# Layer 0's streamed weights: one fp32 matmul per tile in place of three on high and low copies

## The chip, the cores and the metric

One Trainium2 chip, all eight cores, one launch. The metric is the device time of the slowest core in microseconds. Each core has TensorE (PE in the profile; its weight loads are PEld), VectorE (DVE), ScalarE (ACT), GpSimd (POOL) and SyncE (SP, which here only issues DMAs).

## What is computed

Two layers of a decoder with weights of their own, over 256 prompt tokens and 8 sample sequences of one token:

```python
h  = rms_norm(x, g_mix);  z = h @ w_in
# A: GLU -> causal depthwise conv, width 31 -> layer norm -> swish -> @ w_conv_out
# B: retention q/k/v, 4 heads -> group norm -> * silu(rg) -> @ w_ret_out
# C: latent attention: c_q @ w_uq; keys and values from c_kv @ w_uk, @ w_uv; -> @ w_mla_out
x = x + (sig(gA)*yA + sig(gB)*yB + sig(gC)*yC) @ w_out
hf = rms_norm(x, g_ffn)
x = x + (silu(hf @ w_gate) * (hf @ w_up)) @ w_down
x = x + sig(rms_norm(x, g_ple) @ w_ple_gate) * (p[l] @ w_ple_proj)
```

All is float32, D = 1024, the feed-forward width 2816.

## The kernel before

In layer 0 (`wide_layer`) every core computes all 256 prompt tokens and one sample of its own: T = 258 columns, channels on the partitions. Layer 1 (`narrow_layer`) does that only for keys and values, the rest for its own 33 rows.

The weights come as a stream of blocks of 128x1024 floats (512 KB, eight tiles of 128x128), in the order of their use. SP loads block n into `w_raw[n % 8]` (`load_to`, L507), as soon as TensorE has begun block n-7 (`w_begun`). ScalarE makes of it a high copy `w_hi` in float32r, five buffers (`cut_to`, L1307), and GpSimd the low copy `w_lo` = `w_raw` - `w_hi`, in place over `w_raw` (L589). Some blocks of layer 1 are marked otherwise in `KIND` ("D": VectorE makes the low copy, "W": the block is multiplied whole). In layer 0 all 165 blocks are "P", GpSimd's.

The moving operand is split in the same way, ScalarE making the high part and VectorE the low one: `h_hi`/`h_lo` of the normed x (`split_x`), `s_hi`/`s_lo` of the convolution's output, of the retention's, of the attention's and of `mix`, `a_hi`/`a_lo` of the feed-forward activations, `qa_*`, `p_*`. A product of a tile is three matmuls into one bank (`three`, L601 to L603): high by high, high by low, low by high.

A chunk is one output tile of 128 x 258: the contraction's tiles (eight, in conv_out and mla_out 4, in uq 3, in ffn_out 22, in ple_proj 2) accumulate in one of four banks, and VectorE takes it from there, `take` (L1909, times `rstd`) or a sum, and so frees the bank. Stages of layer 0 in order, with blocks: glu 8, qk 8, v 8, rg 8, gate_a 8, conv_out 4, gate_b 8, ret_out 8, kvq 6, uq 3, gate_c 8, mla_out 4, w_out 8, ffn_in 44, ffn_out 22, ple_gate 8, ple_proj 2; 1320 tiles, of which uq's 24 are 96 wide.

Everything is ordered by hand in the text of each engine's program, with semaphores. VectorE weaves the 124 taps of the depthwise convolution (L1925, `taps`) between the takes of qk, v, rg and gate_a; behind them come the layer norm's sums (L693), retention on TensorE and ScalarE, and conv_out. In ffn_in each pair of chunks passes through ScalarE's sigmoid (three activations), then two products on VectorE (L2194, L2197) and the split of the result. After the mixing product L1945 and the adds to x (L1956, L2213) x is normed anew.

Of the kernel before, what the change touches and what calls it, by code (L numbers as in the profile page):

```python
# [70 lines left out]
KIND = ["P"] * B0[LAST]["q_a"]  # L71
# [69 lines left out]
def build(nc, x_in, p_in, stream, uk_in, uv_in, ukt_in, vec_in, tab_in, otab_in, p_own_in, cache_in, pages_in, state_in, conv_in,  # L141
          y_out, ckv_out, kpe_out, ret_prompt_out, ret_sample_out, conv_prompt_out, conv_sample_out):
    ctx = ExitStack()
    with ctx:
# [38 lines left out]
        rstd = place("rstd", [T])  # L183
        rsb = place("rsb", [2, T])
# [18 lines left out]
        s_lo = place("s_lo", [KT, T], F32R)  # L203
        off_u = top[0]

        a_hi = at_offset("a_hi", FT * T, off_g, F32R, [FT, T])
        a_bytes = -(-FT * T * 4 // 32) * 32
        a_lo = at_offset("a_lo", FT * T, off_g + a_bytes, F32R, [FT, T])
        p_raw = at_offset("p_raw", 2 * T, off_g + 2 * a_bytes, F32, [2, T])
        p_hi = at_offset("p_hi", 2 * T, off_s, F32R, [2, T])  # L210
        p_lo = at_offset("p_lo", 2 * T, off_s + 4 * T * 4, F32R, [2, T])
# [34 lines left out]
        qa_hi = at_offset("qa_hi", 3 * T, off_s, F32R, [3, T])  # L246
        qa_lo = at_offset("qa_lo", 3 * T, off_s + 4 * T * 4, F32R, [3, T])
# [5 lines left out]
        cv_hi, cv_lo = s_hi, s_lo  # L253
# [93 lines left out]
        h_low = Sem("h_low", 3 * KT)  # L347
# [27 lines left out]
        conv_high = Sem("conv_high")  # L375
        conv_split = Sem("conv_split")
# [19 lines left out]
        gn_high = Sem("gn_high", HR)  # L396
        gn_low = Sem("gn_low", HR)
# [4 lines left out]
        qa_low = Sem("qa_low")  # L402
# [173 lines left out]
        def _(pool):  # L576
# [17 lines left out]
        def _(pe):  # L594
# [50 lines left out]
            def wide_layer(l):  # L645
                B, C = B0[l], C0[l]

                def stream_chunk(stage, m, kt, rhs, wait_k=None):
                    t0 = m * kt
                    chunk(C[stage] + m, [(B[stage] + (t0 + k) // 8, (t0 + k) % 8 * P) for k in range(kt)], rhs, wait_k=wait_k)  # L650
# [5 lines left out]
                h = (h_hi, h_lo)  # L656
                s_ = (s_hi, s_lo)

                def h_there(w):
                    return lambda k: pe.wait_ge(h_low.s, h_low.at(l, w * KT + k + 1))  # L660
# [83 lines left out]
                pe.wait_ge(conv_split.s, conv_split.at(l, 1))  # L744
                for m in range(KT):
                    stream_chunk("conv_out", m, CT, (cv_hi, cv_lo))
# [14 lines left out]
                pe.wait_ge(gn_low.s, gn_low.at(l, HR))  # L761
                chunks("ret_out", range(8), s_)


                for m in range(6):
                    chunk(C["kvq"] + m, [(B["kvq"] + m, k * P) for k in range(KT)], h)
# [6 lines left out]
                def uq_chunk(hd):  # L773
                    g = min(hd // 3, 2)
                    chunk(C["uq"] + hd, [(B["uq"] + g, ((hd - 3 * g) * 3 + k) * QK) for k in range(3)], (qa_hi, qa_lo), M=QK)

                pe.wait_ge(qa_low.s, qa_low.at(l, 1))
# [93 lines left out]
                pe.wait_ge(mla_split.s, mla_split.at(l, 1))  # L871
# [7 lines left out]
                for m in range(KT):  # L879
                    stream_chunk("ffn_out", m, FT, (a_hi, a_lo), (lambda k: pe.wait_ge(ffn_low.s, ffn_low.at(l, k + 1))) if m == 0 else None)  # L880
# [4 lines left out]
                pe.wait_ge(p_low.s, p_low.at(l, 1))  # L885
                for m in range(KT):
                    stream_chunk("ple_proj", m, 2, (p_hi, p_lo))
# [88 lines left out]
            def narrow_layer(l):  # L976
# [81 lines left out]
                wide_chunks("k", range(2), lambda k: pe.wait_ge(h_low.s, h_low.at(l, k + 1)))  # L1058
# [244 lines left out]
        def _(act):  # L1303
# [50 lines left out]
            def wide_layer(l):  # L1354
                B, C = B0[l], C0[l]

                def split_x(w, gain, there):
                    for k in range(KT):
                        there(k)
                        copy(h_hi[:, k, :], xT[:, k, :], scale=col(l, gain, k)).then_inc(h_high.s, 1)  # L1360
# [68 lines left out]
                act.wait_ge(conv_act.s, conv_act.at(l, 1))  # L1429
                copy(cv_hi[:, 0:CT, :], yconv[:, :, :]).then_inc(conv_high.s, 1)  # L1430
# [29 lines left out]
                gn_hi(0)  # L1460
                gn_square(3)
                gn_rt(2)
                gn_hi(1)
# [3 lines left out]
                gn_hi(2)  # L1467
                gn_hi(3)
# [3 lines left out]
                for m in range(5):  # L1472
# [4 lines left out]
                    if m < 3:  # L1477
                        ins = copy(qa_hi[:, m, :], z, scale=col(l, "g_qa", m))
# [75 lines left out]
                act.wait_ge(uvs_copied.s, uvs_copied.at(l, 1))  # L1554
                copy(s_hi[:, 4:8, :], oM[:, :, :]).then_inc(mla_high.s, 1)
# [1335 lines left out]
```

## Time and profile before

| | us |
|---|---|
| median of 3 runs | 1260.18 (1257.92 to 1262.57) |
| profiled execution, span of the slowest core | 1243.2 |
| spans of the eight cores | 1232.0 to 1243.2 |
| first matmul of layer 1 | 780.50 |

The median is 17.0 us above the profiled span. Of a page: the busy time of an engine says how long it had an instruction in work, and matmuls overlap each other; "idle before" names what ended the wait. A matmul's duration is longer than the distance to the next one, so its pace is read from the starts. GpSimd's low copies are 692.2 us of the whole program, ScalarE's high copies 306.6 us.

### The profile page before, as it was taken

The numbers are of one execution on the slowest core, as the hardware profiler recorded it, in microseconds if no ns is written. First come the engines' busy times: TensorE is split into PE (matmuls) and PEld (weight loads), VectorE is DVE, ScalarE is ACT, GpSimd is POOL, SyncE is SP. The second block draws the span as 40 slices with busy tenths as digits, with TensorE's granted clock in tenths as the row PEclk, the third lists the DMA queues.
The fourth block names the chain that finished last, engine by engine and source line by source line (L and its number), as shares of the span: only waits on it lengthen the run. The fifth ranks groups of instructions, "written<-read, shape, count | busy, mean of one in ns | idle before, by whom it ended". The sixth has DMA issues, their size and how long they took to land.

```text
span 1243.2 us, 16222 instructions; the slowest of 8 cores (1232.0 to 1243.2 us)
## 1 busy us (share of the span) xinstructions
PE 1004.6 (81%) x6269; PEld 814.6 (66%) x6269; DVE 747.2 (60%) x1040; ACT 603.0 (49%) x1120; POOL 694.4 (56%) x287
## 2 busy tenths in 40 slices
PE   3967765899878799898898998788887798679865
PEld 3966754789855689898888998675444493322232
DVE  4798699354464454477777014944885665636674
ACT  3622335356455555544554547335567345335554
POOL 3764335049610026757777977357884516747576
PEclk9978897899977899899999999799788788789977
DMA  8743330255410014564444574337784406479873
GB/s 288 229 142 102 104 101 18 68 161 182 151 44 1 1 52 162 160 212 158 158 155 160 172 225 153 102 120 244 230 234 136 135 1 204 150 244 323 297 239 121
DMA packets 55957, 190.64 MB, mean 153 GB/s; under 512 B 8390, under 2 KB 11782, under 8 KB 55240
## 3 DMA queue, kind: packets, MB, share of 16 engines
q1 hardware_dynamic: 52808, 183.00, 46.2%
q0 software_dynamic: 288, 4.72, 1.2%
q10 hardware_dynamic: 2784, 1.89, 0.5%
q8 instruction: 50, 0.82, 0.3%
q14 instruction: 27, 0.22, 0.1%
HBM read 186.51 MB, written 3.07 MB: 152 GB/s over the span
## 4 chain that ended last, share of the span: by engine, by line
PE 35%; DVE 23%; ACT 11%; issue 5%; DMA 4%; POOL 2%; ACTq 0%; DVEq 0%
PE bank L601 7%; PE bank L602 7%; PE bank L603 7%; DVE zt L2197 4%; DMA w_raw<-in_stream 4%; ACT w_hi L1307 4%; DVE zt L2194 3%; PE bank L1024 2%; PE bank L1009 2%; POOL w_lo L589 2%; PE bank L1010 2%; DVE x_sel L2376 1%; ACT et L1315 1%; PE bank L958 1%; DVE zl L2323 1%
## 5 line engine op out<-in xcount | busy, mean ns | idle before, releaser
L589 POOL TENSOR_TENSOR w_lo<-w_raw,w_hi 128x1024 fp32r<-128x1024 f32 x281 | 692.2, 2485 | 528.7 <-ACT w_hi L1307 528.3
L1307 ACT ACTIVATE w_hi<-w_raw 128x1024 fp32r<-128x1024 f32 x295 | 306.6, 1051 | 218.0 <-DMA w_raw<-in_stream 110.9
L601 PE MATMUL bank<-h_hi,w_hi 128*128 128x258 f32 x1032 | 307.6, 298 | 69.0 <-DVE zt L1909 24.7
L602 PE MATMUL bank<-h_lo,w_hi 128*128 128x258 f32 x1032 | 300.4, 291 | 0.0
L603 PE MATMUL bank<-h_hi,w_lo 128*128 128x258 f32 x1032 | 299.3, 290 | 0.0
L601 PEld LDWEIGHTS bank<-h_hi,w_hi 128*128 128x128 f32 x1032 | 203.9, 198 | 77.4 <-issue 37.2
L602 PEld LDWEIGHTS bank<-h_lo,w_hi 128*128 128x128 f32 x1032 | 205.1, 199 | 0.2
L603 PEld LDWEIGHTS bank<-h_hi,w_lo 128*128 128x128 f32 x1032 | 204.7, 198 | 0.0
L1925 DVE SCALAR_TENSOR_TENSOR yconv<-u_ext,vecs,yconv 128x256 f32<-128x256 f32 x124 | 107.1, 913 | 0.6
L1909 DVE TENSOR_TENSOR zt<-bank,rstd 128x258 f32<-128x258 f32 x108 | 42.7, 417 | 62.6 <-PE bank L603 57.4
L1009 PE MATMUL bank<-w_hi,h_halves 128*97 128x512 f32 (+1 forms) x113 | 54.3, 481 | 16.7 <-DVE h_halves L2348 10.0
L601 PE MATMUL bank<-s_hi,w_hi 128*128 128x258 f32 x192 | 57.0, 297 | 5.2 <-DVE s_lo L2177 5.2
L1024 PE MATMUL bank<-w_raw,h_full 128*33 128x512 f32 (+1 forms) x124 | 59.0, 613 | 0.0
L602 PE MATMUL bank<-s_lo,w_hi 128*128 128x258 f32 x192 | 56.4, 294 | 0.0
L603 PE MATMUL bank<-s_hi,w_lo 128*128 128x258 f32 x192 | 56.3, 293 | 0.0
L2197 DVE TENSOR_TENSOR zt<-zt 128x258 f32<-128x258 f32 x22 | 55.0, 2498 | 0.8
L2194 DVE TENSOR_TENSOR zt<-zt,et 128x258 f32<-128x258 f32 x22 | 33.1, 1503 | 36.1 <-ACT et L1317 36.1
L1009 PEld LDWEIGHTS bank<-w_hi,h_halves 128*97 128x97 f32 (+1 forms) x113 | 21.3, 188 | 48.3 <-issue 16.4
L601 PE MATMUL bank<-a_hi,w_hi 128*128 128x258 f32 x176 | 50.3, 286 | 2.9 <-DVE a_lo L2185 1.7
L1313 ACT ACTIVATE et<-zt 128x258 f32<-128x258 f32 x66 | 27.1, 411 | 50.3 <-DVE zt L1909 50.1
L1009 PE MATMUL bank<-w_hi,a_halves 128*97 128x512 f32 (+1 forms) x76 | 36.4, 478 | 18.4 <-DVE w_lo L2313 7.2
L602 PE MATMUL bank<-a_lo,w_hi 128*128 128x258 f32 x176 | 49.8, 283 | 0.0
(441 smaller groups left out, 1916.5 us busy)
## 6 DMA issues: line engine op xcount, KB each, us to landing
w_raw<-in_stream SPq DMA_DIRECT2D x331, 512.0 KB, 4.4
tab<-in_tab SPq DMA_DIRECT2D x1, 1734.0 KB, 23.1
xT<-in_x SPq DMA_DIRECT2D x1, 1032.0 KB, 5.2
uk<-in_uk SPq DMA_DIRECT2D x2, 512.0 KB, 7.5
uv<-in_uv SPq DMA_DIRECT2D x2, 512.0 KB, 9.2
out_ret_p<-ret_stage ACTq DMA_DIRECT2D x2, 512.0 KB, 6.8
uk_t<-in_ukt SPq DMA_DIRECT2D x2, 512.0 KB, 7.3
out_ckv_o<-ckvT ACTq DMA_DIRECT2D x2, 258.0 KB, 4.2
```

Of the source, the lines that this page charges most:

```text
L589: pool.tensor_tensor(w_lo[n % RAW][:, :], w_raw[n % RAW][:, :], w_hi[SPLIT_NO[n] % HIGH][:, :].bitcast(F32), ALU.subtract)\
L601: a = mm(out, w[0], rhs[0], start=first, stop=False)
L602: mm(out, w[0], rhs[1], start=False, stop=False)
L603: return a, mm(out, w[1], rhs[0], start=False, stop=last)
L1009: a = mm(out[0:64 + rows, :], st.both(k, rows), w[0], start=first, stop=False)
L1024: a = ins = mm(out[0:rows, :], st.whole(k + s, rows), w_raw[n % RAW][:, cols], start=False, stop=False)
L1307: return A(out, in_, ACT.Copy, **kw)
L1313: A(tmp, z, ACT.Exp, scale=-1.0).then_inc(act_step.s, asteps.one())
L1909: tt(zt[:, m % 4, :], bank[c % 4][:, 0:T], rstd[:, :], ALU.mult).then_inc(chunk_free.s, 1)
L1925: stt(yconv[:, ct, 0:TP], u_ext[:, ct, w:w + TP], col(l, "w_dw", ct * 32 + w), yconv[:, ct, 0:TP], ALU.mult, ALU.add)\
L2194: tt(zt[:, g % 4, :], zt[:, g % 4, :], et[:, g % 4, :], ALU.mult).then_inc(dve_step.s, steps.one())
L2197: tt(zt[:, g % 4, :], zt[:, g % 4, :], zt[:, up % 4, :], ALU.mult).then_inc(ffn_a.s, 1)
```

## The change

In layer 0 the streamed blocks are all "W": no high and low copies are made of them, and TensorE multiplies `w_raw` with an unsplit moving operand in one float32 matmul (`whole_chunk`). The splits of the moving operands go too, and their buffers hold the float32 value (`h_all`, `s_all`, `a_all`, `qa_all`; `oT`, `oM`, `mix` and `p_raw` are used as they are). TensorE now waits for the block's landing (`w_loaded`) and for the producer of the operand. SP's program is unchanged. On GpSimd the second gather of the cache stands right behind the first, with its wait. Layer 1 is as before.

```diff
-KIND = ["P"] * B0[LAST]["q_a"]
+KIND = ["W"] * B0[LAST]["k"] + ["P"] * (B0[LAST]["q_a"] - B0[LAST]["k"])
...
             gather(0)
+            pool.wait_ge(t_lat.s, t_lat.at(0, 1))
+            gather(1)
             for n in POOL_LOWS:
-                if n == B0[0]["ffn_in"]:
-
-                    pool.wait_ge(t_lat.s, t_lat.at(0, 1))
-                    gather(1)
                 pool.wait_ge(w_high.s, SPLIT_NO[n] + 1)
...
+            def whole_chunk(c, run, rhs, M=P, wait_k=None):
+
+                if c >= 4:
+                    pe.wait_ge(chunk_free.s, c - 3)
+                out = bank[c % 4][0:M, 0:T]
+                for k, (n, a) in enumerate(run):
+                    if a == 0:
+                        pe.wait_ge(w_loaded[n % RAW].s, (n // RAW + 1) * DMA)
+                    if wait_k is not None:
+                        wait_k(k)
+                    ins = mm(out, w_raw[n % RAW][:, a:a + M], rhs[:, k, :], start=k == 0, stop=k == len(run) - 1)
+                    if a == 0:
+                        ins.then_inc(w_begun.s, 1)
+                ins.then_inc(chunk_ready.s, 1)
...
-                pe.wait_ge(gn_low.s, gn_low.at(l, HR))
-                chunks("ret_out", range(8), s_)
+                pe.wait_ge(gn_y.s, gn_y.at(l, HR))
+                chunks("ret_out", range(8), oT)
...
-                    stream_chunk("mla_out", m, 4, (s_hi[:, 4:8, :], s_lo[:, 4:8, :]))
-                chunks("w_out", range(8), s_, lambda k: pe.wait_ge(mix_low.s, mix_low.at(l, k + 1)))
+                    stream_chunk("mla_out", m, 4, oM)
+                chunks("w_out", range(8), mix, lambda k: pe.wait_ge(mix_done.s, mix_done.at(l, k + 1)))
...
-                        copy(h_hi[:, k, :], xT[:, k, :], scale=col(l, gain, k)).then_inc(h_high.s, 1)
+                        copy(h_all[:, k, :], xT[:, k, :], scale=col(l, gain, k)).then_inc(h_high.s, 1)
...
-                act.wait_ge(conv_act.s, conv_act.at(l, 1))
-                copy(cv_hi[:, 0:CT, :], yconv[:, :, :]).then_inc(conv_high.s, 1)
...
-                for k in range(KT):
-                    cut_to(B["mla_out"] + k // 2 + 1 + AHEAD)
-                    act.wait_ge(mix_done.s, mix_done.at(l, k + 1 if k < 4 else KT))
-                    copy(s_hi[:, k, :], mix[:, k, :]).then_inc(mix_high.s, 1)
...
-                def split_x(w, gain):
-                    for k in range(KT):
-                        v.wait_ge(h_high.s, h_high.at(l, w * KT + k + 1))
-                        stt(h_lo[:, k, :], xT[:, k, :], col(l, gain, k), h_hi[:, k, :].bitcast(F32), ALU.mult, ALU.subtract)\
-                            .then_inc(h_low.s, 1)
+                def norm_x(w):
                     add_squares(l, w)
...
-                    if f:
-                        low(f - 1)
                     sigmoid_there("ffn_in", f)
...
-                    tt(zt[:, g % 4, :], zt[:, g % 4, :], zt[:, up % 4, :], ALU.mult).then_inc(ffn_a.s, 1)
-                low(FT - 1)
+                    tt(a_all[:, f, :], zt[:, g % 4, :], zt[:, up % 4, :], ALU.mult).then_inc(ffn_a.s, 1)
```

On TensorE the program begins with the chunks of glu. In a row's names, `w_raw_52` to `w_raw_59` are the eight buffers of a block, `w_hi_68` on and `w_lo_60` on its copies. Before:

```order
L601 MATMUL bank<-h_hi,w_hi_68 128x258
L602 MATMUL bank<-h_lo,w_hi_68 128x258
L603 MATMUL bank<-h_hi,w_lo_60 128x258
L601 MATMUL bank<-h_hi,w_hi_68 128x258
L602 MATMUL bank<-h_lo,w_hi_68 128x258
```

And now:

```order
L624 MATMUL bank<-h_all,w_raw_52 128x258 x8
L624 MATMUL bank<-h_all,w_raw_53 128x258 x8
L632 MATMUL bank<-et,tab 128x258
L624 MATMUL bank<-h_all,w_raw_54 128x258 x8
L624 MATMUL bank<-h_all,w_raw_55 128x258 x8
```

Three instructions per tile became one; the token sums (L632) keep their place behind the second chunk.

On VectorE, two pairs of chunks of ffn_in, before:

```order
L1909 TENSOR_TENSOR zt<-bank,rstd 128x258 x2
L2185 TENSOR_TENSOR a_lo<-zt,a_hi 128x258
L2194 TENSOR_TENSOR zt<-zt,et 128x258
L2197 TENSOR_TENSOR zt<-zt 128x258
L1909 TENSOR_TENSOR zt<-bank,rstd 128x258 x2
```

And now:

```order
L1880 TENSOR_TENSOR zt<-bank,rstd 128x258 x2
L2146 TENSOR_TENSOR zt<-zt,et 128x258
L2149 TENSOR_TENSOR a_all<-zt 128x258
L1880 TENSOR_TENSOR zt<-bank,rstd 128x258 x2
L2146 TENSOR_TENSOR zt<-zt,et 128x258
```

The low part of the activations (L2185) is gone, and the second product writes where the matmul reads.

## Rows read from the trace of the kernel before

**Rows 1.** The page, part 1: busy us (share of the span) and instructions.

```profile
PE 1004.6 (81%) x6269; PEld 814.6 (66%) x6269; DVE 747.2 (60%) x1040; ACT 603.0 (49%) x1120; POOL 694.4 (56%) x287
```

**Rows 2.** The page, part 5: groups; count | busy us, mean ns | idle before.

```profile
L589 POOL TENSOR_TENSOR w_lo<-w_raw,w_hi 128x1024 fp32r<-128x1024 f32 x281 | 692.2, 2485 | 528.7 <-ACT w_hi L1307 528.3
...
L601 PE MATMUL bank<-h_hi,w_hi 128*128 128x258 f32 x1032 | 307.6, 298 | 69.0 <-DVE zt L1909 24.7
...
L1909 DVE TENSOR_TENSOR zt<-bank,rstd 128x258 f32<-128x258 f32 x108 | 42.7, 417 | 62.6 <-PE bank L603 57.4
```

**Rows 3.** Timeline of TensorE: start us, us, instruction, [idle before <-releaser].

```profile
16.30 0.55 PE L601 MATMUL bank<-h_hi,w_hi 128*128 128x258 f32 x1 [16.30 <-DVE h_lo L1900]
...
48.51 0.28 PE L601 MATMUL bank<-h_hi,w_hi 128*128 128x258 f32 x1
...
129.50 0.66 PE L676 MATMUL bank<-tab,zt 128*128 128x128 f32 x2 [5.38 <-DVE zt L1909]
...
215.78 0.80 PE L693 MATMUL bank<-yconv,tab 128*128 128x258 f32 x1 [13.28 <-DVE yconv L2016]
...
243.71 0.56 PE L601 MATMUL bank<-s_hi,w_hi 128*128 128x258 f32 x1
...
333.22 0.47 PE L601 MATMUL bank<-qa_hi,w_hi 128*96 128x258 f32 x1
...
451.72 0.39 PE L601 MATMUL bank<-h_hi,w_hi 128*128 128x258 f32 x1 [0.82 <-ACT scores L1307]
...
500.24 0.55 PE L601 MATMUL bank<-s_hi,w_hi 128*128 128x258 f32 x1 [3.72 <-DVE s_lo L2177]
...
506.85 0.39 PE L601 MATMUL bank<-s_hi,w_hi 128*128 128x258 f32 x1 [1.49 <-DVE s_lo L2177]
...
529.87 0.36 PE L601 MATMUL bank<-h_hi,w_hi 128*128 128x258 f32 x1 [2.24 <-DVE h_lo L1900]
...
674.70 0.36 PE L601 MATMUL bank<-a_hi,w_hi 128*128 128x258 f32 x1 [0.65 <-issue]
...
742.54 0.36 PE L601 MATMUL bank<-h_hi,w_hi 128*128 128x258 f32 x1 [1.20 <-DVE h_lo L1900]
...
766.30 0.28 PE L601 MATMUL bank<-p_hi,w_hi 128*128 128x258 f32 x1
...
780.50 0.55 PE L601 MATMUL bank<-h_hi,w_hi 128*128 128x258 f32 x1 [2.49 <-DVE h_lo L2361]
```

**Rows 4.** Windows: busy us (count) of PE, PEld, DVE, ACT, POOL; granted clock, DMA, GB/s.

```profile
270.00:300.00 30.00, 30.00 (x252) 30.00 (x252) 11.82 (x19) 21.63 (x37) 24.05 (x11) 1.00 0.57 180
690.00:720.00 30.00, 30.00 (x251) 30.00 (x250) 1.71 (x4) 14.25 (x19) 28.81 (x14) 1.00 0.57 181
```

**Rows 5.** Timeline of VectorE and GpSimd, in gate_a and in ffn_in.

```profile
185.88 1.79 DVE L1925 SCALAR_TENSOR_TENSOR yconv<-u_ext,vecs,yconv 128x256 f32<-128x256 f32 x4
...
187.92 5.93 DVE L1925 SCALAR_TENSOR_TENSOR yconv<-u_ext,vecs,yconv 128x256 f32<-128x256 f32 x4
...
188.35 5.22 POOL L589 TENSOR_TENSOR w_lo<-w_raw,w_hi 128x1024 fp32r<-128x1024 f32 x2 [5.17 <-ACT w_hi L1307]
...
541.14 2.50 DVE L2197 TENSOR_TENSOR zt<-zt 128x258 f32<-128x258 f32 x1
```

**Rows 6.** Timeline of TensorE: its fp32 products in both layers.

```profile
257.95 3.65 PE L753 MATMUL bank<-oT,tab 128*128 128x258 f32 x16
261.44 1.91 PE L758 MATMUL bank<-et,tab 128*128 128x258 f32 x8
...
1086.04 1.90 PE L1024 MATMUL bank<-w_raw,a_full 128*33 128x512 f32 x4
1087.87 0.47 PE L1009 MATMUL bank<-w_hi,a_halves 128*97 128x512 f32 x1
```

**Rows 7.** Timeline of ScalarE at the start.

```profile
12.38 1.06 ACT L1307 ACTIVATE w_hi<-w_raw 128x1024 fp32r<-128x1024 f32 x1 [10.36 <-DMA w_raw<-in_stream]
```

**Rows 8.** Timeline of VectorE in ple_proj.

```profile
768.85 2.11 DVE L2213 TENSOR_TENSOR xT<-xT,zt 128x258 f32<-128x258 f32 x1
```

More of the change, by code:

```diff
@@ L183, in build @@
         rstd = place("rstd", [T])
+        h_all = at_offset("h_all", KT * T, names["h_hi"][0], F32, [KT, T])
         rsb = place("rsb", [2, T])
@@ L649, in stream_chunk @@
                     t0 = m * kt
-                    chunk(C[stage] + m, [(B[stage] + (t0 + k) // 8, (t0 + k) % 8 * P) for k in range(kt)], rhs, wait_k=wait_k)
+                    whole_chunk(C[stage] + m, [(B[stage] + (t0 + k) // 8, (t0 + k) % 8 * P) for k in range(kt)], rhs, wait_k=wait_k)
                 def chunks(stage, ms, rhs, wait_k=None):
@@ L760, in wide_layer @@
                 chunks("gate_b", range(8), h)
-                pe.wait_ge(gn_low.s, gn_low.at(l, HR))
-                chunks("ret_out", range(8), s_)
+                pe.wait_ge(gn_y.s, gn_y.at(l, HR))
+                chunks("ret_out", range(8), oT)
                 for m in range(6):
-                    chunk(C["kvq"] + m, [(B["kvq"] + m, k * P) for k in range(KT)], h)
+                    whole_chunk(C["kvq"] + m, [(B["kvq"] + m, k * P) for k in range(KT)], h)
                 pe.wait_ge(kvq_act.s, kvq_act.at(l, 3))
@@ L774, in uq_chunk @@
                     g = min(hd // 3, 2)
-                    chunk(C["uq"] + hd, [(B["uq"] + g, ((hd - 3 * g) * 3 + k) * QK) for k in range(3)], (qa_hi, qa_lo), M=QK)
-                pe.wait_ge(qa_low.s, qa_low.at(l, 1))
+                    whole_chunk(C["uq"] + hd, [(B["uq"] + g, ((hd - 3 * g) * 3 + k) * QK) for k in range(3)], qa_all, M=QK)
                 uq_chunk(0)
@@ L884, in wide_layer @@
                 chunks("ple_gate", range(2, 8), h)
-                pe.wait_ge(p_low.s, p_low.at(l, 1))
+                pe.wait_ge(p_loaded.s, p_loaded.at(l, DMA))
                 for m in range(KT):
-                    stream_chunk("ple_proj", m, 2, (p_hi, p_lo))
+                    stream_chunk("ple_proj", m, 2, p_raw)
             def sample_query(l):
@@ L1477, in wide_layer @@
                     if m < 3:
-                        ins = copy(qa_hi[:, m, :], z, scale=col(l, "g_qa", m))
+                        ins = copy(qa_all[:, m, :], z, scale=col(l, "g_qa", m))
                     ins.then_inc(kvq_act.s, 1)
@@ L2084, in wide_layer @@
                     kvq(m)
-                for m in range(3):
-                    v.wait_ge(kvq_act.s, kvq_act.at(l, m + 1))
-                    ins = stt(qa_lo[:, m, :], zt[:, m, :], col(l, "g_qa", m), qa_hi[:, m, :].bitcast(F32), ALU.mult, ALU.subtract)
-                ins.then_inc(qa_low.s, 1)
-                v.wait_ge(qa_low.s, qa_low.at(l, 1))
+                v.wait_ge(kvq_act.s, kvq_act.at(l, 3))
                 kvq(4)
@@ L2174, in wide_layer @@
                 gated_sum("mla_out", mix_done)
-                for k in range(KT):
-                    v.wait_ge(mix_high.s, mix_high.at(l, k + 1))
-                    tt(s_lo[:, k, :], mix[:, k, :], s_hi[:, k, :].bitcast(F32), ALU.subtract).then_inc(mix_low.s, 1)
                 add_to_x("w_out")
-                split_x(1, "g_ffn")
-                def low(f):
-                    v.wait_ge(ffn_high.s, ffn_high.at(l, f + 1))
-                    tt(a_lo[:, f, :], zt[:, 2 * f % 4, :], a_hi[:, f, :].bitcast(F32), ALU.subtract).then_inc(ffn_low.s, 1)
+                norm_x(1)
                 for f in range(FT):
```

69 lines of the change are left out of this document (15 added, 54 removed).

## Prediction, made blind

> **What bounds the kernel now.** I read the page's engine line first [rows 1]: TensorE is busy for 1004.6 of 1243.2 us, GpSimd for 694.4, VectorE for 747.2. No engine is at its limit all the time, so the bound has to be found stretch by stretch. The groups of the page [rows 2] tell what the streamed weights cost: each 128x1024 block gets a low copy on GpSimd (2485 ns) from a high copy on ScalarE, and each 128x128 tile three matmuls. Layer 0 has 165 blocks with 1320 tiles; 24 of them, the 96-wide ones of uq, sit in a chain of head norms that TensorE doesn't set, so I count 1296.
>
> Then I cut layer 0 by the first matmul of each stage [rows 3] and asked what each stretch waits for. Three kinds appear. Where TensorE is never idle, 30.00 of 30.00 us, it makes 252 and 251 matmuls in 30 us at a granted clock of 1.00 [rows 4]: 0.119 us each, 0.358 us for a tile of three. Those are gate_b to kvq, gate_c, ffn_out, ple_gate. In ffn_in VectorE is as slow as TensorE. From qk to the layer norm of the convolution VectorE is the bound: 256 dense tiles would take 256 x 0.358 = 91.6 us, and the stretch from 48.51 to 215.78 lasts 167.3, with 13.28 us of idleness just before 215.78 that a VectorE write ends [rows 3].
>
> Why VectorE is slow there is the second thing to see [rows 5]. Four convolution taps took 1.79 us when GpSimd was idle and 5.93 us from 187.92 on, while GpSimd made two low copies from 188.35 to 193.57. In ffn_in a 258-column product of two SBUF tiles, some 0.42 us if it costs what the reads of PSUM of its size do (417 ns, [rows 2]), took 2.50 us. VectorE's ops with two SBUF inputs stand still while GpSimd subtracts.
>
> **The change, part by part.** (a) *The product.* Three matmuls at 0.119 become one fp32 matmul, which the trace records as two MATMUL rows. The nearest rows are the fp32 sums of ones over 258 columns with 128x128 weights [rows 6]: 16 records from 257.95 to the next line's first at 261.44, so 0.218 us each, 0.436 us a tile. That is 0.078 us more than 0.358. The other fp32 row is the whole-weight product of layer 1, 512 columns: four records from 1086.04 to 1087.87, 0.4575 each; scaled to 258 columns 0.231, or 0.461 a tile, with the switch from one kind of matmul to the other in it. From below, a record could cost what a matmul of the same columns costs now, 0.119, or 0.238 a tile and a large gain, but the row of 0.218 excludes that: it has the same columns and the same 128x128 weights, loaded once per record. I take its 0.436, allow 0.430 to 0.442 as its own range (a hundredth either way in 16 records, a wait per block), and keep 0.461 as the far end.
>
> The Trainium skill (FP8 and Floating Point Precision, TensorE Precision Notes) says that true FP32 takes four passes through the array. Four passes at this kernel's 0.119 per pass would be 0.478 a tile, and the sum below would come out 54 us higher; the row with 0.436 speaks for passes that cost less than a pass of the three does now.
>
> (b) *What goes.* In layer 0 all GpSimd subtractions go (165 of the 281 of [rows 2]), 165 high copies on ScalarE at 1.06 us [rows 7], and the splits of every moving operand on ScalarE and VectorE. In layer 1 all stays; its first four blocks are still cut during ple_proj. Beside TensorE the freed time is worth nothing by itself. It counts where a stretch waits for it.
>
> (c) *The queues.* SP's loads keep their order and their condition (block n is fetched when block n-7 has begun), so 512 KB per 3.5 us are wanted, 150 GB/s, where the dense rows move 180 [rows 4]. The second cache gather on GpSimd stands behind one wait and nothing is queued behind it but layer 1's subtractions. A matmul now waits for the weight's landing and not for two copies after it. Weights still arrive seven blocks ahead.
>
> The sum, stretch by stretch, between the starts of [rows 3], before against after:
> Start to qk (48.51). ScalarE makes a weight copy of 1.06 us before its first x copy, and VectorE's split holds the first matmul until 16.30. After the change the first weight's landing, 12.38, sets it [rows 7]. One chunk at low clock (8 x 0.87 = 7.0), one at 3.5, token sums 0.4, six at 3.49: 12.4 + 31.8 = 44.2. Gain 4.3.
> qk to the layer norm (167.3). VectorE needs per chunk one PSUM read (417 ns, [rows 2]) and four taps (1.79, [rows 5]), 2.2 us; in rg six taps, a read and a product, 3.5: level with TensorE's 8 x 0.436 = 3.49, for eight chunks, before 2.2 again in gate_a. So TensorE becomes the bound: 256 x 0.436 = 111.6; three turns of v and k, 1.3 each (the row at 129.50 has 0.66 for about a quarter of one, 2.6, at the low clock after 5.38 of idleness [rows 3]; half of it with the array busy just before), plus some 3.8 of waits for VectorE and ScalarE around them; 1.8 for the last take, two taps and one add. 121.1, gain 46.2.
> Layer norm and retention (27.9). A chain of small steps between ScalarE, VectorE and TensorE, none on GpSimd. Its first sums run at low clock after those 13.28 us. Gain 1.5.
> conv_out to uq (89.5): 208 tiles, TensorE's own. Loss 208 x 0.078 = 16.2.
> uq and attention (118.5): small steps, GpSimd idle for most of it. Gain 1.
> gate_c, mla_out, w_out (78.2): 160 tiles, loss 12.5. The waits for the split of mix, 3.72 and 1.49, and of x, 2.24, go [rows 3], since a chunk needs only its last of eight tiles late. Net loss 5.0.
> ffn_in (144.8): 352 x 0.436 = 153.5 and 0.4 for the sums. VectorE's blocked products [rows 5] fall to some 0.42, so it needs under 2.5 us per pair of chunks, behind TensorE's 6.98. Loss 9.1.
> ffn_out (67.8): 176 x 0.436 = 76.7. Loss 8.9.
> ple_gate (23.8): 64 tiles and the sums, 28.3. Loss 4.5.
> ple_proj (14.2): VectorE's adds of 2.11 us [rows 8] are held by the low copies of layer 1's first blocks, which stay. Gain 1.
> Gains 4.3 + 46.2 + 1.5 + 1 + 1 = 54.0; losses 16.2 + 5.0 + 9.1 + 8.9 + 4.5 = 43.7. Net 10.3 us faster: span 1243.2 - 10.3 = 1232.9. The median of the runs is 17.0 above the profiled span, which I keep: 1249.9, so **1250**.
>
> **Rivals.** *Fresh weights aren't hidden under fp32 passes.* The three matmuls take 0.119 although their columns run through faster than that, so each may be paced by its load; if an fp32 record pays the same way, a tile costs between 0.461 [rows 6] and 0.478, a loss of another 32 to 54 us: 1282 to 1304. This is the one that ends slower; it decides from 0.444 a tile on (10.3 us over 1296 tiles), only 0.008 above my value. For it: the sums of [rows 6] load the same ones each time. Against it: loads there are still recorded once per matmul. 12%.
> *The clock gives way.* The array now streams nearly without a gap for 150 us at a time. At 1.00 today with all 30.00 us busy [rows 4]; each hundredth less would cost 5.7 us of 565, so 0.98 eats the gain, and 0.90 gives 1313. The trace has no such level in a dense stretch. 8%. The Trainium skill (TensorE: Matmul & The Clock Gate, The HAM clock gate) tells of a peak-current limit at 13/16 once three cores of a die run dense matmuls, which would make it about 1380; the dense rows at 1.00 on a program of eight cores speak against it.
> *The blocked VectorE ops have another cause*, and taps stay slow: the 46.2 aren't won, some 1296. The rows beside each other leave little room. 4%.
> *More is won*: ScalarE without copies shortens the chains of attention and uq and ple_proj's tail by 10 to 15: 1237. 6%.
>
> **How the numbers follow.** Forecast 70%, with its own range 1238 to 1264 (tile 0.430 to 0.442, waits in qk to gate_a 5 us either way). The threshold of a half per cent, about what a measurement of this kernel can tell from no change, lies at 1253.9 and 1266.5. Of the forecast's 70 I give 46 to below, 21 to within, 3 to above. Faster 0.46 + 0.06 = 0.52; within 0.21 and a little of the first rival, 0.22; slower 0.26. The range leaves out the clock, the slow taps and the upper half of the first rival, and what is under 1234: 1234 to 1286.
>
> **What would show it.** The streamed product's records start 0.218 us apart (0.23 would be the first rival); granted clock 1.00 over ffn_in; taps at 0.48 us throughout; the layer norm's first sum at about 165 with under 3 us of idleness before it; ffn_in about 154 us long and ffn_out 77; the first matmul at 12.4; layer 1 beginning some 10 us earlier than 780.50 and then as long as before. The prediction is wrong if a tile isn't within 0.006 of 0.436 or if qk to gate_a still waits for VectorE.

## The result: 1280 us, slower by 1.6%, and the profile after

The changed kernel takes 1280.31 us (median of 4 runs, 1277.87 to 1297.54) against 1260.31 (4 runs, 1257.92 to 1262.57) of the kernel before: a ratio of 1.016, 95% interval 1.0134 to 1.0186. Medians here and below are of all runs; a ratio with an interval leaves out the slow runs, in which one die ran longer at a lower clock. The prediction was 1250, within 1234 to 1286. The forecast sign was wrong. That the time lies in the range is luck: the range reached up for a rival that the traces refute, and left out the one that happened.

The page of the profiled execution, with TensorE, VectorE and GpSimd to be set beside [rows 1], and the groups that answer to [rows 2] and [rows 5]:

```profile
PE 1126.4 (88%) x4949; PEld 847.5 (66%) x4949; DVE 543.8 (42%) x976; ACT 428.2 (33%) x918; POOL 293.0 (23%) x122
...
L624 PE MATMUL bank<-h_all,w_raw 128*128 128x258 f32 x1824 | 443.5, 410 | 15.5 <-DMA w_raw<-in_stream 14.7
...
L571 POOL TENSOR_TENSOR w_lo<-w_raw,w_hi 128x1024 fp32r<-128x1024 f32 x116 | 290.8, 2528 | 535.3 <-ACT w_hi L1302 535.3
...
L1896 DVE SCALAR_TENSOR_TENSOR yconv<-u_ext,vecs,yconv 128x256 f32<-128x256 f32 x124 | 53.1, 478 | 0.6
```

The convolution's taps on the page of the kernel before:

```profile
L1925 DVE SCALAR_TENSOR_TENSOR yconv<-u_ext,vecs,yconv 128x256 f32<-128x256 f32 x124 | 107.1, 913 | 0.6
```

The freed engines are freed as expected: GpSimd 694.4 to 293.0 us, VectorE 747.2 to 543.8, and a tap costs 478 ns on the mean for 913. TensorE, with 1320 fewer instructions, is busy for 121.8 us more. Its timeline on core 0, to be set beside [rows 3]:

```profile
10.95 1.63 PE L624 MATMUL bank<-h_all,w_raw 128*128 128x258 f32 x3 [10.95 <-DMA w_raw<-in_stream]
...
32.22 1.20 PE L624 MATMUL bank<-h_all,w_raw 128*128 128x258 f32 x2 [3.75 <-DMA w_raw<-in_stream]
...
178.09 1.14 PE L689 MATMUL bank<-yconv,tab 128*128 128x258 f32 x4 [1.70 <-DVE yconv L1987]
...
202.88 1.64 PE L624 MATMUL bank<-s_all,w_raw 128*128 128x258 f32 x3
...
310.96 0.38 PE L624 MATMUL bank<-qa_all,w_raw 128*96 128x258 f32 x1
...
424.58 0.48 PE L624 MATMUL bank<-h_all,w_raw 128*128 128x258 f32 x1 [0.82 <-ACT scores L1302]
...
509.79 1.47 PE L624 MATMUL bank<-h_all,w_raw 128*128 128x258 f32 x6
...
685.05 1.25 PE L624 MATMUL bank<-a_all,w_raw 128*128 128x258 f32 x5
...
764.45 0.82 PE L624 MATMUL bank<-h_all,w_raw 128*128 128x258 f32 x3
...
796.65 1.76 PE L624 MATMUL bank<-p_raw,w_raw 128*128 128x258 f32 x6
...
809.41 0.36 PE L583 MATMUL bank<-h_hi,w_hi 128*128 128x258 f32 x1 [3.01 <-DVE h_lo L2310]
```

The layer norm's sum no longer waits 13.28 us for VectorE but 1.70. But ffn_in lasts from 509.79 to 685.05, 175.3 us where the sum had 153.9, and nothing is waited for in it. Its windows on core 0 (columns as in [rows 4], the granted clock behind the five engines):

```profile
510.00:685.00 175.00, 175.00 (x706) 148.71 (x705) 37.22 (x90) 29.26 (x70) 0.00 (x0) 0.87 0.44 132
...
557.00:572.00 15.00, 15.00 (x58) 12.63 (x57) 3.23 (x8) 2.28 (x6) 0.00 (x0) 0.81 0.42 120
574.00:579.00 5.00, 5.00 (x24) 4.34 (x24) 1.62 (x4) 0.78 (x2) 0.00 (x0) 1.00 0.38 105
688.00:718.00 30.00, 30.00 (x140) 26.05 (x139) 1.28 (x3) 2.45 (x6) 0.00 (x0) 1.00 0.47 150
```

The granted clock comes down to 0.81, between the two levels, 1.00 (2.4 GHz) and 0.50 (1.2 GHz), of the profile shown before, and goes back to 1.00 again and again, with the array busy without a gap. At 1.00 there are 140 matmuls in 30 us, 0.214 us each; at 0.81, 58 in 15 us, 0.259. Read from the starts of neighbouring records the medians are 0.217 and 0.265 us, a ratio of 1.22 (1.00 / 0.81 is 1.23). The clock records of core 0 add up to 283 us at 0.81, all of it in layer 0, those of the other seven cores to 223 to 288 us; those of the profile shown before have none.

### The profile page after: what moved, and what is told of

Its sections match the earlier page's. It is cut to its first block, busy times and chain, and to the rows that moved or that the text cites. A ratio compares the mean times of both kernels' runs of the same rounds, so it can differ in the third digit from the quotient of the medians.

```text
span 1280.0 us, 12986 instructions; the slowest of 8 cores (1255.3 to 1280.0 us)
## 1 busy us (share of the span) xinstructions
PE 1126.4 (88%) x4949; PEld 847.5 (66%) x4949; DVE 543.8 (42%) x976; ACT 428.2 (33%) x918; POOL 293.0 (23%) x122
## 3 DMA queue, kind: packets, MB, share of 16 engines
q1 hardware_dynamic: 52808, 183.00, 46.5%
## 4 chain that ended last, share of the span: by engine, by line
PE 57%; DVE 12%; ACT 5%; DMA 5%; issue 3%; POOL 2%; ACTq 0%; DVEq 0%
PE bank L624 36%; DMA w_raw<-in_stream 5%; PE bank L1019 3%; POOL w_lo L571 2%; PE bank L1004 2%; PE bank L584 2%; PE bank L583 2%; PE bank L585 2%; PE bank L1005 2%; ACT w_hi L1302 1%; DVE x_sel L2325 1%; PE bank L953 1%; PE bank L894 1%; DVE zl L2272 1%; PE bank L904 1%
## 5 line engine op out<-in xcount | busy, mean ns | idle before, releaser
L624 PE MATMUL bank<-h_all,w_raw 128*128 128x258 f32 x1824 | 443.5, 410 | 15.5 <-DMA w_raw<-in_stream 14.7
L624 PEld LDWEIGHTS bank<-h_all,w_raw 128*128 128x128 f32 x1824 | 374.8, 206 | 80.2 <-issue 15.1
L571 POOL TENSOR_TENSOR w_lo<-w_raw,w_hi 128x1024 fp32r<-128x1024 f32 x116 | 290.8, 2528 | 535.3 <-ACT w_hi L1302 535.3
L1302 ACT ACTIVATE w_hi<-w_raw 128x1024 fp32r<-128x1024 f32 x130 | 134.3, 1052 | 132.9 <-DMA w_raw<-in_stream 83.5
L624 PE MATMUL bank<-a_all,w_raw 128*128 128x258 f32 x352 | 79.6, 390 | 0.0
L624 PEld LDWEIGHTS bank<-a_all,w_raw 128*128 128x128 f32 x352 | 68.5, 195 | 10.9
L1896 DVE SCALAR_TENSOR_TENSOR yconv<-u_ext,vecs,yconv 128x256 f32<-128x256 f32 x124 | 53.1, 478 | 0.6
L1005 PE MATMUL bank<-w_lo,h_halves 128*33 128x512 f32 (+1 forms) x113 | 49.6, 439 | 0.0
L1019 PEld LDWEIGHTS bank<-w_raw,h_full 128*33 128x33 f32 (+1 forms) x124 | 13.2, 120 | 41.0 <-issue 41.0
L583 PE MATMUL bank<-h_hi,w_hi 128*128 128x258 f32 x120 | 35.7, 298 | 4.5 <-DVE h_lo L2310 3.0
L583 PE MATMUL bank<-uk_hi,ct_hi 128*128 128x256 f32 (+1 forms) x128 | 39.1, 305 | 0.0
```

Of the source, the lines that this page charges most:

```text
L583: a = mm(out, w[0], rhs[0], start=first, stop=False)
L624: ins = mm(out, w_raw[n % RAW][:, a:a + M], rhs[:, k, :], start=k == 0, stop=k == len(run) - 1)
L1005: return a, mm(out[0:rows, :], st.high(k, rows), w[1], start=False, stop=False)
L1019: a = ins = mm(out[0:rows, :], st.whole(k + s, rows), w_raw[n % RAW][:, cols], start=False, stop=False)
L1302: return A(out, in_, ACT.Copy, **kw)
L1896: stt(yconv[:, ct, 0:TP], u_ext[:, ct, w:w + TP], col(l, "w_dw", ct * 32 + w), yconv[:, ct, 0:TP], ALU.mult, ALU.add)\
```

## Experiments

"Cut" is short for a granted clock of 0.81 below. Beside the two kernels' own results three sets of four kernels ran, each set on a chip of its own and with runs of the kernel before beside it: 1262.85, 1254.21 and 1265.25 us at the median. The zeros on some cores, the zeros in ffn_in, the first mixed kernel and the early loads belong to the first set, the mixed kernel with the early loads, the kernel before with zeros, the changed one with zeros once more and the kernel before's last profile to the third, the rest to the second.

**Mixed kernel.** From the kernel before; whole fp32 products only where VectorE was the bound and in conv_out, x split afterwards for the three matmuls of the rest.

```diff
-KIND = ["P"] * B0[LAST]["q_a"]
+KIND = ["W"] * B0[0]["gate_b"] + ["P"] * (B0[LAST]["q_a"] - B0[0]["gate_b"])
...
-                chunks("qk", range(8), h)
+                chunks("qk", range(8), h_all)
...
+                act.wait_ge(chunk_ready.s, C["gate_a"] + KT)
+                for k in range(KT):
+                    copy(h_hi[:, k, :], xT[:, k, :], scale=col(l, "g_mix", k)).then_inc(h_high.s, 1)
                 cut_to(B["gate_b"] + AHEAD)
```

> Whole fp32 products only in glu to gate_a and conv_out of layer 0, where VectorE and GpSimd held TensorE; from gate_b on the three matmuls on high and low copies as before. h is split after gate_a while conv_out runs. Theory (the relief of VectorE is real, the loss comes from the dense fp32 stretches behind it, where the granted clock falls to 0.81 for 15 us at a time): conv_out starts at about 203 as in the changed kernel, against 243.71 before, and all behind it lasts as long as before, so about 1260 - 38 = 1222. Rival (fp32 products lose everywhere and the early gain needs the whole of layer 0 unsplit): above 1250.

Measured: 1235.87 us at the median of 4 runs (1218.95 to 1280.49) against 1262.85. The expected 1222 came in two of the four runs (1218.95 and 1220.17); the other two (1251.58 and 1280.49) had lower clocks. In the profiled execution the cores ranged from 1185.5 to 1218.4. Two of them in the three-matmul part, core 0 in ret_out and then core 4 in gate_b:

```profile
245.00:260.00 15.00, 15.00 (x128) 15.00 (x127) 10.25 (x11) 5.39 (x6) 15.00 (x7) 1.00 0.57 187
...
245.00:260.00 15.00, 15.00 (x115) 15.00 (x114) 1.72 (x5) 12.86 (x25) 14.45 (x7) 0.81 0.49 174
```

So a stretch of three-matmul products is cut as well; the cut isn't a property of fp32 matmuls. And it costs these less: 128 to 115 in 15 us, 0.117 to 0.130 us, 11% more time for each, where an fp32 record needs 22% more.

**Zeros in ffn_in alone.** The changed kernel with layer 0's feed-forward input scaled by zero (its feed-forward product is left out in value).

```diff
-                        copy(h_all[:, k, :], xT[:, k, :], scale=col(l, gain, k)).then_inc(h_high.s, 1)
+                        copy(h_all[:, k, :], xT[:, k, :], scale=0.0 if w == 1 else col(l, gain, k)).then_inc(h_high.s, 1)
```

> The changed kernel with the moving operand of ffn_in written as zeros (scale 0.0 in the copy ahead of it); the activations behind it and so the moving operand of ffn_out are zero too. Same instructions, same waits. Leaves out layer 0's feed-forward product. Theory (the clock is cut for the current that the array draws): granted clock 1.00 in ffn_in and ffn_out, ffn_in 154 us in place of 175, records 217 ns apart, 1280 - 24 = about 1256. Rival (the clock is cut for how many columns the array streams, or the instruction rate): 0.81 episodes as before, 175 us, 1280.

Measured: 1258.98 and 1379.72 us. In the profiled one no core was cut inside ffn_in, but cores 2 to 5 were from 115 to 280 us and some in layer 1. Since other kernels of this set went through ffn_in with full data and uncut, this one tells little by itself.

**Zeros on some cores.** The changed kernel with an all-zero weight stream on cores 2, 3 and 7, whose products are left out in value.

```diff
+    still = {"stream": np.zeros_like(same["stream"])}
+
...
-        both = {**same, **{n: np.ascontiguousarray(a) for n, a in of_core(c).items()}}
+        both = {**same, **(still if c in (2, 3, 7) else {}), **{n: np.ascontiguousarray(a) for n, a in of_core(c).items()}}
```

> The changed kernel with a stream of zero weights on cores 2, 3 and 7, so that cores 0 and 1 of die 0 and cores 4, 5 and 6 of die 1 work with real weights. The streamed products of the three cores are left out. Theory (the limit is a die's, and goes by the sum of its cores' load): die 0 with two loaded cores keeps 1.00 in ffn_in on all four, 154 us; die 1 with three has fewer 0.81 episodes than with four, 154 to 169 us. Rival (each core's own load, or the chip's): cores 0 and 1 show 0.87 as before and the idle-fed ones 1.00, or all are alike.

Measured: 1286.07 us, one run. Span and mean clock by core:

```profile
core 0: 1284.3 us, clock 0.866
core 1: 1282.6 us, clock 0.861
core 2: 1218.9 us, clock 0.922
core 3: 1223.0 us, clock 0.924
core 4: 1259.2 us, clock 0.877
core 5: 1255.5 us, clock 0.884
core 6: 1216.9 us, clock 0.925
core 7: 1224.7 us, clock 0.922
```

Cores 0 and 1 were cut for 406 and 410 us, the zero-fed cores of the same die not at all; the cut isn't common to a die. In every profile that shows it, it came over cores 0 and 1, 2 and 3, 4 and 5, 6 and 7 by pairs, the long stretches with starts within some microseconds and a few short ones on one core alone. Core 6, with full data beside a zero-fed core 7, wasn't cut; as full pairs also escape at times, one run doesn't show why.

**All eight first blocks loaded ahead of the constant table.** The changed kernel, for the wait of 3.75 us for a weight at 32.22.

```diff
-            load_to(4)
+            load_to(RAW)
```

> The changed kernel with all first eight weight blocks loaded ahead of the 1734 KB table, in place of four. Theory (in glu the matmuls wait for blocks that queue behind the table, 3.75 us at 32 and more in small pieces): qk starts 3 to 5 us earlier than 49.76 and the time falls by that, 1276. Rival (glu's time is lost to the clock at 0.81 and 0.5 alone): qk starts at the same time, 1280.

Measured: 1284.75 us at the median of 6 runs, 1227.42 to 1287.14. In the profiled execution cores 0 to 3 were never cut and took 1210.8 to 1221.8 us, cores 4 to 7 were cut for 261 to 271 us and took 1251.0 to 1258.2. qk began at 41.3 on core 0 and at 41.3 to 43.5 on all eight; on uncut cores without this edit (the changed kernel again and its zero runs, below) it begins at 44.7 to 48.9. The wait was worth 4 to 5 us and doesn't explain the 20: even so the median is 21.9 above the kernel before beside it. One run, 1227.42, had no core below a mean clock of 0.917. It multiplied full data, and with the early loads it is 20 us faster than the fastest run of the kernel before with full data, 1247.32.

**The changed kernel once more, another chip.**

> The changed kernel as it is, on this chip and beside the others. If the chip sets the pattern, the first one's (0.81 in episodes of 5 to 15 us with full clock between, on every core) need not come back: pairs of cores either go without any cut, then with a span of 1215 to 1227 us at a mean clock of 0.92, or have long stretches at 0.81, then 1250 to 1287 at 0.86 to 0.88. On a core without a cut ffn_in takes 153 to 155 us and ffn_out 76.5 to 78, and the whole span is 10 to 20 us below 1243.2: the prediction's sum. If the sum itself is wrong, an uncut core takes 1235 us or more.

Measured: 1264.62 us at the median of 10 runs (1251.81 to 1366.16) against 1254.21, a ratio of 1.0058, 95% interval 1.0015 to 1.0102. Again cores with and without a cut stand side by side:

```profile
core 2: 1229.7 us, clock 0.921
core 3: 1219.7 us, clock 0.921
core 4: 1247.2 us, clock 0.897
core 5: 1257.4 us, clock 0.894
```

Core 3 is the prediction's case, 1.00 wherever it is dense; so are cores 2, 6 and 7, with spans up to 1229.7. Its timeline and a window of ffn_in:

```profile
166.56 1.79 PE L689 MATMUL bank<-yconv,tab 128*128 128x258 f32 x7 [1.70 <-DVE yconv L1987]
...
193.57 0.78 PE L624 MATMUL bank<-s_all,w_raw 128*128 128x258 f32 x1
...
296.07 1.25 PE L624 MATMUL bank<-qa_all,w_raw 128*96 128x258 f32 x5
...
410.83 0.48 PE L624 MATMUL bank<-h_all,w_raw 128*128 128x258 f32 x1 [0.82 <-ACT scores L1302]
...
490.70 0.60 PE L624 MATMUL bank<-h_all,w_raw 128*128 128x258 f32 x2
...
644.55 0.82 PE L624 MATMUL bank<-a_all,w_raw 128*128 128x258 f32 x3
...
721.27 1.03 PE L624 MATMUL bank<-h_all,w_raw 128*128 128x258 f32 x4
...
762.35 0.55 PE L583 MATMUL bank<-h_hi,w_hi 128*128 128x258 f32 x1 [2.06 <-DVE h_lo L2310]
```

```profile
500.00:530.00 30.00, 30.00 (x140) 26.04 (x139) 7.54 (x19) 5.93 (x15) 0.00 (x0) 1.00 0.56 156
```

ffn_in takes 153.85 us here, ffn_out 76.72, and layer 1 begins at 762.35, where the sum had 770.2.

**Zeros for all weights, on all cores.** The changed kernel, with `still` from above in every core's inputs; every product is left out in value, no instruction is.

> The changed kernel with a stream of weights that is all zeros on all eight cores; it leaves out every product's value, but no instruction. Theory that the cut follows what the array's data draw: no core of any run has a stretch at 0.81, all spans 1210 to 1230 us, mean clock 0.92. Theory that it follows the kind and density of the matmuls whatever they multiply: the same share of cores is cut as in the changed kernel beside it, and the slowest core takes 1260 to 1287 us.

Measured: 1233.74 us (4 runs, 1233.18 to 1234.27), a ratio to the kernel before beside it of 0.9859 (0.9806 to 0.9911). No core of any run had a mean clock under 0.911, no profile record is at 0.81, and all eight cores are dense at once. Core 0 and core 7 in ffn_in:

```profile
500.00:530.00 30.00, 30.00 (x139) 26.06 (x138) 7.99 (x20) 7.06 (x17) 0.00 (x0) 1.00 0.49 144
...
500.00:530.00 30.00, 30.00 (x140) 26.04 (x139) 8.00 (x20) 7.09 (x17) 0.00 (x0) 1.00 0.50 142
```

In the changed kernel beside it 22 of 40 pairs of cores (10 runs) had a mean clock under 0.912. The kind and the density of the matmuls are the same, and the spans, 1217.9 to 1231.5, are those of uncut cores with data, 1219.7 to 1229.7. So the cut depends on the data that the kernel works on. That it is the array's own data, and not the same zeros on their way through the DMAs and the other engines, is likely but not shown. The Trainium skill (TensorE: Matmul & The Clock Gate, The HAM clock gate) says of the 13/16 limit that it depends on the data and that all-zero operands don't trip it. The trace agrees: it has no record at 0.81. The same section has it take the whole die, once three of its cores are dense; in the run with zeros on some cores two loaded cores of die 0 were cut alone, and here a die's dense cores split into pairs with it and without. The measurement decides.

**The kernel before with the same zeros**, and the changed one once more beside it; again every product is left out in value.

> The kernel before with a stream of weights that is all zeros on all eight cores; it leaves out every product's value, but no instruction. Beside the changed kernel with the same zeros this takes the clock out of the comparison. Uncut cores of before took 1230 to 1248 us and those of the changed kernel 1215 to 1232. If the prediction's sum is right at full clock: spans of 1230 to 1248 us here, the slowest near 1248, and the changed kernel with zeros is faster by 1.0 to 1.4% (12 to 17 us of the slowest core). If the changed kernel only seems faster because its zeros spare it more than they would spare this one, this kernel with zeros too falls well under its uncut spans, to 1235 or less.

> The changed kernel with zeros for weights on all cores once more, beside the kernel before with the same zeros: 1233 to 1235 us again, no core below a mean clock of 0.91.

Measured: 1247.54 us (4 runs, 1246.30 to 1252.72) and 1233.14 (4 runs, 1232.62 to 1236.03). With the clock out of the comparison the change saves 14.4 us, 1.2% (1233.14 / 1247.54 is 0.9885). zero_before keeps the spans that the uncut cores of before have with data, 1234.6 to 1245.3, so zeros spare little but the cut. In one of its four runs cores 4 and 5 had a mean clock of 0.877 and 0.873 and 1250.9 us; whether that was a cut no profile tells, and with only the streamed weights at zero (the attention's own weights keep their data) it may have been.

**The kernel before twice more**, for its profile.

> The kernel before as it is, for a second profiled execution. Its profiled span of 1243.2 us with no row below a granted clock of 1.00 but the cold ones stands 17 us under its median, and in its runs beside the first experiments single cores take 1232 to 1242 us at a mean granted clock of 0.89 to 0.90, others 1254 to 1262 at 0.85 to 0.86. Theory that the cut of the clock to 0.81 is no property of fp32 products: this profile shows stretches at 0.81 as well, on the cores of about 1256 us, in sum 100 to 150 us of them, and somewhere in the dense three-matmul stretches the pace is 0.119 x 16 / 13 = 0.147 us. Theory that only fp32 matmuls draw the cut: no stretch at 0.81 on any core, and the cores of 1256 us owe their lower mean clock to longer cold stretches at 0.50.

> The kernel before once more, for a profile of an execution in which a pair of its cores has the lower mean clock (0.85 or 0.87) that 18 of 52 pairs showed in the runs beside the last experiments. If that is the same cut: on such a pair rows at 0.81 for 150 to 300 us of dense three-matmul stretches, where 15 us hold 115 matmuls in place of 127, and the pair is only 8 to 15 us longer than the others, for 150 us some 3/5 of what the changed kernel pays. If the lower mean is something else: no row at 0.81.

Measured: the first took 1249.67 us and had no core cut; so it shows no cut in this kernel. Its spans are instructive all the same: 1249.67 is 1.8 above its slowest core's 1247.9. The other took 1265.55 us, with every core cut: core 0 for 151 us, core 4 for 345. Core 4, with its windows in ffn_in and ffn_out:

```profile
core 4: 1263.7 us, clock 0.838
```

```profile
555.00:620.00 65.00, 64.86 (x477) 63.79 (x476) 48.19 (x50) 34.55 (x60) 47.81 (x20) 0.81 0.48 162
...
725.00:755.00 30.00, 30.00 (x227) 30.00 (x226) 1.29 (x3) 12.33 (x16) 23.53 (x10) 0.81 0.68 212
```

227 matmuls in 30 us against 251 in [rows 4]. ffn_out takes 5.1 us more than before (71.75 from its first matmul to its last, 66.64 on the core of [rows 3]), ffn_in with 69 us of cut only 1.2 more (145.4 against 144.2), as VectorE paces it anyway. Up to conv_out it is the same. Core 4 was cut for 61 us before conv_out's first matmul, which comes no later than on core 4 of the run with zeros (this run first, then that one):

```profile
243.08 0.56 PE L601 MATMUL bank<-s_hi,w_hi 128*128 128x258 f32 x1
...
243.07 0.56 PE L601 MATMUL bank<-s_hi,w_hi 128*128 128x258 f32 x1
```

In all, 345 us at 0.81 cost core 4 18.4 us against 1245.3 with zeros.

**GpSimd's load put back.** The changed kernel with 32 subtractions of 128x1024 on buffers that nothing else uses then.

```diff
+            for i in range(2):
+                pool.memset(w_hi[i][:, :].bitcast(F32), 0.0).then_inc(spare.s, 1)
+            for i, n in enumerate(range(B0[0]["qk"], B0[0]["conv_out"])):
+                pool.wait_ge(spare.s, 2 + i)
+                pool.wait_ge(w_begun.s, n + 1)
+                pool.tensor_tensor(w_hi[2][:, :], w_hi[0][:, :].bitcast(F32), w_hi[1][:, :].bitcast(F32), ALU.subtract)\
+                    .then_inc(spare.s, 1)
...
+                act.wait_ge(spare.s, 2 + B["conv_out"] - B["qk"])
```

> The changed kernel with 32 subtractions of 128x1024 on GpSimd, one for each block that TensorE begins in qk to gate_a, on buffers that nothing else uses there; no engine waits for them. If GpSimd's subtractions were what held the convolution's taps: the taps go back from 0.48 us to about 0.9 on the mean, and the time from the first matmul of qk to the layer norm's first sum goes from 128 to 155 to 167 us, TensorE waiting for VectorE again at its end by over 8 us. If the splits of the moving operand and the waits for the copies did it: taps stay at 0.48 us and the stretch at 120 to 130.

Measured: 1286.05 us at the median of 2 runs. The taps of the profiled execution's slowest core in the page, and two other ops of VectorE beside GpSimd's on core 2, which wasn't cut:

```profile
L1906 DVE SCALAR_TENSOR_TENSOR yconv<-u_ext,vecs,yconv 128x256 f32<-128x256 f32 x124 | 86.2, 743 | 0.6
```

```profile
87.16 2.58 DVE L1969 TENSOR_TENSOR qk<-zt,tab 64x258 f32<-64x258 f32 x1
...
91.83 0.42 DVE L1968 TENSOR_TENSOR qk<-zt,tab 64x258 f32<-64x258 f32 x1
92.28 2.59 DVE L1969 TENSOR_TENSOR qk<-zt,tab 64x258 f32<-64x258 f32 x1
...
87.12 2.35 POOL L573 TENSOR_TENSOR w_hi<-w_hi,w_hi 128x1024 fp32r<-128x1024 f32 x1 [2.77 <-PE bank L632]
92.24 2.35 POOL L573 TENSOR_TENSOR w_hi<-w_hi,w_hi 128x1024 fp32r<-128x1024 f32 x1 [2.77 <-PE bank L632]
...
203.89 3.68 PE L697 MATMUL bank<-yconv,tab 128*128 128x258 f32 x8 [5.97 <-DVE yconv L1997]
```

L1969 and L1968 are ops of one size; the one on which GpSimd's 2.35 us fall takes 2.58 us, the other 0.42. A tap takes 743 ns on the mean, and qk to the norm's sum 158.5 us (45.4 to 203.9) where an uncut core without the load needs 120.8. GpSimd's load alone brings back 37.7 us of the 46.5 that the change takes from that stretch on an uncut core (167.3 to 120.8); the expected 8 us of waiting at its end were 5.97.

**Mixed kernel with the early loads.** Both edits together.

> Whole fp32 products from glu to conv_out, where VectorE was the bound, and three matmuls in the rest, as in the first mixed kernel, with all eight of the first blocks loaded ahead of the table. From the changed kernel at full clock: 61 us less before conv_out's end than before, none of the losses behind it, and the earlier loads take 4 us from glu. Uncut cores 1180 to 1200 us, cores with a cut up to 1225, the median 1205 to 1240: faster than before by 2 to 4%. If the gain of the first stretch is given back behind it (x is split again for gate_b beside conv_out), uncut cores take 1215 or more.

Measured: 1236.78 us at the median of 8 runs (1234.27 to 1238.55) against 1265.25, 2.3% less. On this chip every core was cut: cores 0 to 3 for some 150 us (1199.7 to 1211.2 in the profiled execution), cores 4 to 7 for 340 to 472 us (1224.8 to 1232.5), over the 1225 that I had allowed such cores.

## Why the prediction was wrong

Stretch by stretch, in us; core 3 is that of the changed kernel once more, core 0 that of the profile in the section on the result, and the boundary to qk, where no row begins, is counted off in the records:

| stretch | predicted | core 3, uncut | core 0, cut for 283 |
|---|---|---|---|
| start to qk | 44.2 | 45.7 | 49.8 |
| qk to the norm's sum | 121.1 | 120.8 | 128.3 |
| norm and retention | 26.4 | 27.0 | 24.8 |
| conv_out to uq | 105.7 | 102.5 | 108.1 |
| uq and attention | 117.5 | 114.8 | 113.6 |
| gate_c to w_out | 83.2 | 79.9 | 85.2 |
| ffn_in | 153.9 | 153.9 | 175.3 |
| ffn_out | 76.7 | 76.7 | 79.4 |
| ple_gate | 28.3 | 28.3 | 32.2 |
| ple_proj | 13.2 | 12.8 | 12.8 |
| layer 1 | 462.7 | 457.4 | 470.6 |

In the last row the cut has no direct part, as core 0 has none in layer 1: with zeros layer 1 lasts from 457.1 to 469.5 us, by core and run. Core 3 was among the shortest cores already before, at 1232.0 us to the 1243.2 of the core of [rows 3]; the longest uncut core of the same profile took 1229.7.

*The product* (part a): right. 153.85 us for 352 tiles and the token sums is 0.436 a tile; neither 0.461 nor four passes at 0.119. The first rival falls.

*What goes* (b) and VectorE's relief: right, in size and in cause, as GpSimd's load put back shows. The third rival falls.

*The queues* (c): small and wrong. There is a wait of 3.75 us for a weight in glu, and loading all eight blocks first is worth 4 to 5 us.

*The stretches* of layer 0: within 3.3 us each on the uncut core, mostly on the fast side: conv_out to uq lost 13.0 of the 16.2 forecast, gate_c to w_out 1.7 of 5.0. The fourth rival's 10 to 15 us more are not seen: the slowest core with zeros took 1231.5 us, where the sum had 1232.9.

*The step that failed* is the clock: "At 1.00 today with all 30.00 us busy" taken as 1.00 for every execution, of either kernel. The one profile with those rows was also the reason for setting aside the limit at 13/16. The step failed twice.

First, in the price: the sum was made at full clock, and the profiled execution of the changed kernel has the cut for 283 us (core 0), which put off the start of its layer 1 by 45 us (809.4, where it is 764.0 and 764.9 with zeros). Second, in the base: "The median of the runs is 17.0 above the profiled span, which I keep". Of these 17.0 some 1.8 lie around a span (1281.87 with 1280.0 as the slowest core after, 1249.67 with 1247.9 before; 1.75 to 2.07 in every run whose cores are on record). The rest is the distance between a profiled execution without a cut and timed runs that took longer. That these had the cut is inferred: the clocks of the result's timed runs of the kernel before are not on record, but in the three sets each of its runs above 1252 us had cores at a mean clock of 0.875 or less, where the cores of its two profiles without a cut have 0.889 to 0.899. The distance was thus a sign of the very thing that the rival needed. Against uncut executions the forecast was good: 1232.9 and 1.8 around it, 1234.7, against a measured 1233.1 to 1233.7 with zeros.

Neither sign by which the prediction would have called itself wrong came: a tile costs 0.436, and from qk to the norm's sum 120.8 us are left on an uncut core, 1.70 of them a wait for VectorE. Of its signs of being right, a granted clock of 1.00 over ffn_in failed (0.87), and with it the 154 us for ffn_in and the earlier start of layer 1 (809.41 in place of some 770).

The account of the 20 us, with the times with zeros taken over from the other chips. What the cut adds is the median less the time with zeros, so the columns close by construction:

| | before | changed | difference |
|---|---|---|---|
| zeros, no cut | 1247.5 | 1233.4 | -14.1 |
| what the cut adds, the result's chip | 12.8 | 46.9 | +34.1 |
| median, the result's chip | 1260.3 | 1280.3 | +20.0 |
| what the cut adds, the second set's chip | 6.7 | 31.2 | +24.5 |
| median, the second set's chip | 1254.2 | 1264.6 | +10.4 |

In the second set the changed kernel's 31 us are measured on the spot (1264.62 to 1233.74), and in the third the kernel before's are 17.7 (1265.25 to 1247.54). So what the cut adds to one kernel differs by chip, and the 12.8 on the result's chip is a remainder that no profile there shows.

Why the same cut costs the changed kernel more is read from the traces, by the start of layer 1, since the length of layer 1 varies by core. Against the same cores with zeros, the 16 cut cores of the changed kernel's three profiles with data (the result's, the second set's, the one with zeros on some cores) begin it later by 0.17 us for each us at 0.81 before it (0.14 to 0.21; at 796.9 to 811.5 in the result's profile, 756.4 to 766.9 with zeros). For the eight cores of the kernel before it is 0.07 (0.05 to 0.11 on seven, 0.21 on one; at 787.4 to 796.5 with the cut, 776.7 to 782.5 with zeros). A matmul of the three gives way by less than the clock does: at 0.81 it takes 0.132 (227 in 30 us), 11% more. An fp32 record gives way by as much as the clock: 22%. And where VectorE paced TensorE, qk to gate_a and ffn_in, the kernel before hid nearly all of it (69 us of cut in ffn_in cost 1.2, and 61 us up to conv_out nothing that shows); the change removes that cover. The two effects are seen in the windows; their shares of the 34 us were not measured apart.

The second rival had this mechanism with 8%, and "each hundredth less would cost 5.7 us" prices it roughly for the changed kernel: 283 us at 0.81 take 9.4 hundredths off the mean over 565 dense us (283 x 0.1875 / 565), 54 us by that price, where layer 0 took 45 more. What it lacked was the reading that the kernel before already pays a part. The 1380 for a clock at 13/16 throughout was too high, as the clock was cut only for a part of the time, 223 to 288 us of some 565 dense ones on the eight cores of this profile.

Not settled: when a pair of cores gets the cut and for how long. With full data it differs between chips, pairs and runs, from none to 472 us (the mixed kernel with the early loads).

## What to carry to other kernels

A kernel's dense stretches at full clock in one profile don't say that its timed runs had it. When the median stands well above the profiled span, look at the mean clock of every core and run before keeping the difference as a constant, and run once with zero operands: here that gave the time without the cut.

Before an engine's cover is removed or a product is made of fewer, longer passes, ask what a lower clock would cost in the new form. Here the cheaper instruction count is worth using where VectorE was the bound (the mixed kernels, 2.1 and 2.3% faster than before by their medians), and not where TensorE was. The mixed kernels ran in the first and the third set only, and had the cut too.

## What was unexpected in the hardware

The granted clock has a third value, 0.81, which comes and goes under an unbroken load; it strikes pairs of cores; it comes in three-matmul products and in fp32 ones; and with zero weights the changed kernel showed no sign of it in 8 runs on eight cores (mean clock 0.911 or more). With it a dense fp32 record takes 0.265 us for 0.217, a matmul of the three 0.132 for 0.119.
